# A blocked triangular inverse spread over two pipeline slots, with eight projection pieces a slot in place of twelve

## What was changed

Levels 2 and 4 of tile i stay in its own slot; levels 8 and 16 and the closing q32 and d32 move to the next slot, where that tile is c. The two halves run side by side in one slot: q2 with q8, u2 with u8, q4 with q16, u4 with u16. Chunk 1 of a tile (y1, x1, s1, o1) moves one slot later still, to tile p = s-2, so the walk has one slot more. L_T, L_T_off, U, U_T and Q get two buffers each. The 96 or 120 projection products of a slot are cut into eight pieces. ScalarE writes the kept part of the token shift straight into the mix, GpSimd adds to it in place, and the x_hi split, the scans and several own-token steps stand at other places of their engines' order. The diff is cut to its core: the shares, the order of the steps, and TensorE's slot.

```diff
-FILL_SHARES = (10, 10, 10, 10, 10, 10, 10, 10, 10, 10, 10, 10)
+FILL_SHARES = (15, 15, 15, 15, 15, 15, 15, 15)
...
-    steps = [("lora_w", e), ("lora_a", e), ("L", i), ("ak0", i), ("ak1", i), ("y0", c), ("bkT0", i), ("bkT1", i),
-             ("x00", c), ("x01", c), ("kk", e),
-             ("q2", i), ("s0", c), ("u2", i), ("y1", c), ("o0", own_c), ("q4", i), ("x10", c), ("x11", c), ("u4", i), ("q8", i),
-             ("s1", c and s < tiles), ("o1", own_c), ("mean", s == CONV + 1), ("var", s == CONV + 7), ("ar0", own_i), ("yT", own_y), ("u8", i), ("ar1", own_i), ("q16", i), ("vT", i),
-             ("rs", s % 2 and 0 <= (s + 3) // 2 < tiles // 2), ("bonus", own_i), ("u16", i), ("q32", i), ("d32", i)]
+    if s == tiles + 1:
+        return ["y1", "x10", "x11", "out0", "out1", "o1", "yT"]
+    steps = [("lora_w", e), ("lora_a", e), ("L", i), ("ak0", i), ("ak1", i),
+             ("q2", i), ("q8", c), ("y1", p), ("u2", i), ("u8", c), ("x10", p), ("x11", p),
+             ("q4", i), ("q16", c), ("kk", e), ("s1", p and s - 2 < tiles - 1), ("o1", own_p),
+             ("bkT0", i), ("bkT1", i), ("ar0", own_i), ("ar1", own_i), ("yT", own_y),
+             ("u4", i), ("u16", c), ("y0", c), ("mean", s == CONV + 1), ("var", s == CONV + 7),
+             ("q32", c), ("d32", c), ("vT", i), ("bonus", own_i),
+             ("x00", c), ("x01", c), ("s0", c), ("rs", s % 2 and 0 <= (s + 3) // 2 < tiles // 2), ("o0", own_c)]
...
-    first_slot, last_slot = -4, tiles + 1
+    first_slot, last_slot = -4, tiles + 2
...
-    LD = sb("L_T", [P, NH, QB])
-    LO = sb("L_T_off", [P, NH, QB])
-    U = sb("U", [P, NH, QB])
+    LD = sb("L_T", [P, 2, NH, QB])
+    LO = sb("L_T_off", [P, 2, NH, QB])
+    U = sb("U", [P, 2, NH, QB])
...
-            act.activation(keep[:, g % 2], raw[:, g % 2], ACT.Copy, scale=mq[:, o:o + 1])
+            act.activation(mix[:, m % 2, o], raw[:, g % 2], ACT.Copy, scale=mq[:, o:o + 1])
...
-            pool.tensor_tensor(out[:, 1:], past[:, b, 0:RB - 1], keep[:, b, 1:], ADD)
+            pool.tensor_tensor(out[:, 1:], out[:, 1:], past[:, b, 0:RB - 1], ADD)
...
+            fill(0)
+            level_q(2, i)
+            level_q(8, c)
+            if has_p:
+                form_y(1)
+            fill(1)
+            level_u(2, i)
+            level_u(8, c)
+            if has_p:
+                form_x(1)
+            fill(2)
+            level_q(4, i)
+            level_q(16, c)
+            if has_e:
...
+                ring.filled(last, ("kk", s))
+            if has_p:
+                form_state(1)
...
+            if has_i:
+                for ck in range(2):
...
+                    ring.filled(last, (f"bkT{ck}", s))
+            fill(3)
...
+            level_u(4, i)
+            level_u(16, c)
+            if has_c:
+                form_y(0)
...
+            fill(4)
+            off_q()
+            fill(5)
+            off_d()
...
+            fill(6)
+            if has_c:
+                form_x(0)
+            fill(7)
+            if has_c:
+                form_state(0)
```

More of the change, by code:

```diff
@@ L791, in out_bank @@
             return [acc[:, ct] for ct in range(2)]
-        return [ring[(f"out{ct}", tiles)][:] for ct in range(2)]
+        return [ring[(f"out{ct}", tiles + 1)][:] for ct in range(2)]
     def units_in(s):
@@ L1042, in slot @@
                 last.then_inc(rhs_ready, 1)
-            hook(2)
+            if s % 2 == 0 and 2 <= m < blocks:
+                split_x()
+            if ("rs", s) in ring.at and s > first_slot + 1:
+                squares((s + 3) // 2)
             hook(3)
[L1045 to L1068, removed]
+            if 0 <= u < OWN_TILES:
                 ring.wait_filled(act, ("yT", s))
@@ L1089, in slot @@
                 ring.drained(last, ("vT", s))
[L1090 to L1108, removed]
-            if own_tile(c):
-                act.wait_ge(cen_ready, c - first_own + 1)
-                if c > first_own:
-                    act.wait_ge(sq_summed, c - first_own)
-                act.activation(osq[:], O[:, c % 2], ACT.Square).then_inc(osq_ready, 1)
-            if s % 2 == 0 and 2 <= m < blocks:
-                squares(m)
+            hook(6)
+            if own_tile(c):
+                copy_out(0, s)
+            hook(7)
         act.wait_ge(c_loaded, 16 * n_consts)
@@ L1432, in own_steps @@
                 yield from normed_by_steps(u)
-            elif u == 1:
-                yield from normed(u)
-                for _ in range(4):
-                    yield
-                yield from scale_out(u - 1)
-            elif u == 2:
-                yield from normed(u)
-                yield
-                yield from scale_out(u - 1)
             else:
@@ L1446, in centre @@
             o = O[:, c % 2]
-            for ck in range(2):
-                ring.wait_drained(v, (f"o{ck}", s))
+            ring.wait_drained(v, ("o0", s - 1))
+            ring.wait_drained(v, ("o1", s))
             if c > first_own:
@@ L1549, in take_x @@
                                  (f"x{ck}{par}", s))
             def take_state(ck):
-                if c == tiles - 1 and ck == 1:
+                n = c - ck
+                if n == tiles - 1 and ck == 1:
                     return
@@ L1622, in form_A @@
                 v.tensor_tensor(A[:], chunked(k0[:]), W[:, :, :, 0:CH], MUL).then_inc(A_ready, 1)
-            level_q(2)
-            if has_c:
-                take_state(0)
-            tick()
-            hook(3)
-            tick()
-            level_u(2)
-            tick()
-            hook(4)
-            turn(2)
-            tick()
-            level_q(4)
-            tick()
-            if has_c:
+            if 0 <= u < OWN_TILES:
+                squares_summed(u)
+            if has_i:
+                v.wait_ge(LM_ready, i + 1)
+                if i >= 2:
+                    ring.wait_filled(v, ("q32", s - 1))
+                ring.wait_filled(v, ("L", s))
+                l = LD[:, i % 2]
+                ch.link(v.tensor_tensor(l, halves(("L", s))[:, 0], LM[:], MUL))
+                ch.link(v.tensor_tensor(odd_cols(U0T[:], 1), odd_cols(l, 1), odd_cols(over(cst("pair"), NH), 1), MUL))
+                ch.link(v.tensor_tensor(odd_cols(U0T[:], 1), odd_cols(U0T[:], 1), odd_cols(over(cst("eye"), NH), 1), ADD))
+                v.transpose(U[:, i % 2], U0T[:]).then_inc(turned_low, 1)
+                for par in range(2):
+                    rows = quad(par, 0)
+                    last = v.tensor_tensor(LO[rows, i % 2], halves(("L", s))[rows, 1],
+                                           bc(rhs[rows, i % 2].rearrange("p c a -> p (c a)"), QB), MUL)
+                ring.drained(last, ("L", s))
+                ring.wait_drained(v, ("L", s))
+                v.sem_inc(L_ready, 1)
@@ new lines, in slot @@
+            hook(0)
+            level_q(2, i)
+            level_q(8, c)
+            if has_i:
+                if has_p:
+                    ring.wait_filled(v, ("y1", s))
+                for par in range(2):
+                    ak = ring.whole((f"ak{par}", s))
+                    ring.wait_filled(v, (f"ak{par}", s))
+                    for ck in range(2):
+                        last = v.tensor_tensor(every_second(AS[half(ck), i % 2, ck], par), ak[half(ck)],
+                                               over(cst("before")[half(ck)], NP), MUL)
+                    ring.drained(last, (f"ak{par}", s))
@@ L1638, in slot @@
+            for b in range(NP):
+                scan(b)
+            hook(1)
+            level_u(2, i)
+            level_u(8, c)
+            turn(2, i)
+            turn(8, c)
+            if u >= 0:
+                tick()
+            if has_p:
                 take_x(1)
-            tick()
-            hook(5)
-            if s == -2:
+            if u >= 0:
+                tick()
+            hook(2)
+            if s == first_slot + 2:
                 v.wait_ge(hi_ready, 2)
                 v.tensor_tensor(xlo[:, 1], xt[:], xhi[:, 1].bitcast(F32), SUB).then_inc(lo_ready, 1)
-            tick()
@@ L1660, in slot @@
+            if has_p:
+                take_state(1)
+            if own_tile(i):
+                form_R(i)
+            if u >= 0:
+                tick()
+                tick()
+            hook(3)
+            level_u(4, i)
+            level_u(16, c)
+            turn(4, i)
+            turn(16, c)
+            for _ in steps if s >= first_own else ():
+                pass
             if own_tile(i):
                 mask_R(0, s)
-            level_q(16)
-            if own_tile(i):
                 mask_R(1, s)
@@ L1676, in slot @@
                 conv_taps(2)
+            hook(4)
             conv_step(s)
+            tick()
+            tick()
             if s == first_own - 1:
                 head_rates()
-            hook(10)
-            if own_tile(c):
-                centre(c, s)
-            hook(11)
+            for _ in steps:
+                pass
+            hook(5)
             level_d()
```

(132 more changed lines are left out.)

557 lines of the change are left out of this document (216 added, 341 removed).

## The computation

```python
h = rmsnorm(x, pre_g)                     # (4096, 1024)
p = h @ w_in                              # r, k, v, z, decay and rate inputs, and the conv group
ps = token_shift(p[..., :N_SHIFT], mu)    # p + (previous token - p) * mu
decay = exp(-exp(w_log)); a = sigmoid(a0 + ad @ a_up); kk = normalised k * k_k
def step(state, inp):                     # 8 heads of 64x64, one token after the other
    sa = einsum('bhvk,bhk->bhv', state, -kk_t)
    state = state * w_t[:, :, None, :] + sa[..., None] * (kk_t * a_t)[:, :, None, :] \
            + v_t[..., None] * k_t[:, :, None, :]
    y = einsum('bhvk,bhk->bhv', state, r_t)
...
y_rwkv = (group_norm(y) + bonus) * silu(z_r)
y_conv = silu(layer_norm(causal_conv(u * sigmoid(gt)))) * silu(z_c)
x = x + rmsnorm(concat([y_rwkv, y_conv]) @ w_out, post_g)
```

## Where the time went without the edit

| what | value |
| --- | --- |
| time, median of 3 runs | 1311.11 us (1310.79 to 1311.9) |
| profiled execution, its own time | 1305.21 us |
| its span on the slowest core | 1303.4 us |
| spans of the eight cores | 1292.7 to 1303.4 us |
| TensorE matmul busy | 1204.0 us (92%), 30884 instructions |
| TensorE weight load busy | 1064.2 us (82%) |
| VectorE busy | 880.5 us (68%) |
| ScalarE busy | 719.6 us (55%) |
| GpSimd busy | 596.9 us (46%) |
| chain that ended last | PE 69%, DVE 19%, issue 6%, ACT 5%, POOL 1%, DMA 1% |

### Profiler output for the unedited kernel

One profiled execution on the slowest core, in us unless ns is written; L12 is line 12 of the kernel. 1 busy time (PEld: TensorE's weight loads), 2 busy tenths in 40 slices (PEclk: granted clock), 3 DMA queues, 4 the chain that ended last, 5 costly groups with the idle time before them and its releaser, 6 DMA issues.

```text
span 1303.4 us, 68619 instructions; the slowest of 8 cores (1292.7 to 1303.4 us)
## 1 busy us (share of the span) xinstructions
PE 1204.0 (92%) x30884; PEld 1064.2 (82%) x30884; DVE 880.5 (68%) x1983; ACT 719.6 (55%) x1685; POOL 596.9 (46%) x872
## 2 busy tenths in 40 slices
PE   4999989999999999999999998999999999998897
PEld 3988988888888888888888888888888888986653
DVE  4899676778686867676666665776665657666542
ACT  4333367566566565655666665657666566545231
POOL 2444265464646464545363645363636364444011
PEclk8999989999999999999999999999999999999899
DMA  6424311020102020202010201010202020241101
GB/s 193 166 104 140 121 66 68 4 69 4 68 4 69 4 69 4 68 4 68 4 68 5 68 5 68 5 68 5 69 4 101 4 69 12 60 133 52 35 28 39
DMA packets 18707, 71.36 MB, mean 55 GB/s; under 512 B 2032, under 2 KB 2160, under 8 KB 16368
## 3 DMA queue, kind: packets, MB, share of 16 engines
q1 hardware_dynamic: 18416, 66.97, 15.1%
HBM read 61.72 MB, written 5.24 MB: 51 GB/s over the span
## 4 chain that ended last, share of the span: by engine, by line
PE 69%; DVE 19%; issue 6%; ACT 5%; POOL 1%; DMA 1%; DVEq 0%; SPq 0%; ACTq 0%; POOLq 0%
PE b_acc L1701 26%; PE b_banks L548 7%; PE b_banks L1823 6%; PE b_banks L1838 5%; PE b_banks L1807 5%; DVE b_X_V L1562 4%; PE b_banks L1885 2%; PE b_banks L1909 2%; PE b_acc L1750 2%; PE b_banks L1923 2%; PE b_acc L1738 2%; PE b_banks L2025 1%; DVE b_A_Ak L1530 1%; PE b_banks L1851 1%; PE b_banks L1864 1%
## 5 line engine op out<-in xcount | busy, mean ns | idle before, releaser
L1701 PE MATMUL b_acc<-b_x_hi,b_w_hi 128*128 128x256 f32 x1152 | 336.1, 292 | 4.5 <-DVE b_raw L1372 2.5
L1701 PE MATMUL b_acc<-b_x_hi,b_w_lo 128*128 128x256 f32 x1152 | 336.2, 292 | 0.0
L1701 PE MATMUL b_acc<-b_x_lo,b_w_hi 128*128 128x256 f32 x1152 | 334.5, 293 | 0.8 <-issue 0.8
L914 ACT ACTIVATE b_keep<-b_raw,b_mu 128x256 f32<-128x256 f32 x144 | 73.2, 508 | 284.8 <-DVE b_raw L1372 283.7
L1701 PEld LDWEIGHTS b_acc<-b_x_hi,b_w_hi 128*128 128x128 f32 x1152 | 219.0, 190 | 8.6 <-DVE b_raw L1372 2.9
L1701 PEld LDWEIGHTS b_acc<-b_x_hi,b_w_lo 128*128 128x128 f32 x1152 | 219.0, 190 | 5.8 <-issue 1.4
L1701 PEld LDWEIGHTS b_acc<-b_x_lo,b_w_hi 128*128 128x128 f32 x1152 | 217.9, 190 | 6.2 <-issue 1.6
L1147 POOL COPY b_carry<-b_raw 128x1 f32<-128x1 f32 x144 | 35.3, 245 | 291.5 <-ACT b_raw L915 290.4
L1218 POOL TENSOR_TENSOR b_k_mod<-b_k_mod,b_mix 128x512 f32<-128x512 f32 x32 | 41.3, 1290 | 176.9 <-DVE b_log_W L1539 174.4
L1372 DVE TENSOR_TENSOR b_raw<-b_acc,b_rs 128x256 f32<-128x256 f32 x144 | 60.2, 418 | 76.2 <-PE b_acc L1701 74.8
L1823 PEld LDWEIGHTS b_banks<-b_U,b_L_T 32*32 32x32 f32 x8192 | 81.6, 106 | 31.1 <-DVE b_U L1593 9.3
(11 more groups left out here) (224 smaller groups left out, 2896.8 us busy)
## 6 DMA issues: line engine op xcount, KB each, us to landing
b_xT<-in_xT_seen SPq DMA_DIRECT2D x16, 1024.0 KB, 4.9
b_xT<-in_x_seen SPq DMA_DIRECT2D x15, 1024.0 KB, 5.3
a_w<-in_w_units SPq DMA_DIRECT2D x20, 512.0 KB, 5.2
b_mix<-in_w_prefix SPq DMA_DIRECT2D x8, 576.0 KB, 5.7
a_xT<-in_xT_own SPq DMA_DIRECT2D x4, 544.0 KB, 7.9
own_mix<-a_mix SPq DMA_DIRECT2D x8, 256.0 KB, 2.3
b_ow_conv<-in_w_out SPq DMA_DIRECT2D x2, 1024.0 KB, 5.4
b_ow_gated<-in_w_out SPq DMA_DIRECT2D x2, 1024.0 KB, 5.0
```

Source lines behind the costliest of these rows:

```text
L914: act.activation(keep[:, g % 2], raw[:, g % 2], ACT.Copy, scale=mq[:, o:o + 1])
L1701: last = pe.matmul(pj[g % 2], w[:, o, kb], x[:, m % 2, kb], start=kb == 0 and n == first_term, stop=kb == KB - 1 and n == last_term)
```

## Measured

Run time went up by 10.3%.

The change made the kernel 10% slower: 1443.28 us (median of 4 runs, 1441.68 to 1462.27) against 1311.51 us, a ratio of 1.103 (95% interval 1.094 to 1.113).

The account below looks back on a forecast made before the run. The prediction took TensorE to bound the walk: 1311 us, less 18 for fewer pieces, less 20 for idle time, plus 2 for a longer end, gave 1275 us, with a range of 1248 to 1303 us.

Parts of the forecast that it names:

- TensorE bounds the walk: Between 620 and 1100 us TensorE is busy 452.4 of 480 us, VectorE 316.2; no arithmetic goes away.
- Four pieces less a slot: TensorE's changes between projection pieces and small products: about 0.15 us saved per piece less, about 18 us over some 30 slots.
- A third to a half of the idle time gone: TensorE's idle time in the walk, 1.8 us a slot: 0.7 us a slot would go, about 20 us.
- y for the new state: Largest named TensorE wait, L1562 to L1807, 10.2 us in 800; the change puts other steps between dependent pairs.
- two batches side by side let one VectorE delay serve both: In a slot, q and u of two tiles stand side by side; part of the 0.7 us a slot idle gain.
- The end, 2 us longer: Extra last slot has little work to hide latencies, but slots 30 and 31 have half as many levels in a row.
- The strongest way to slower: VectorE and GpSimd queues make a projection result wait for its bank every slot, 0.7 us more; slower by over 0.2%: 0.14.
- the rival's allowance for a longer end: Part of the slower case of about 1319 us: the kernel's end is longer by 5 us.

## Afterwards

### Why the prediction was wrong

The main cause of the measured outcome: TensorE ran out of instructions, and ran at half clock (the lower of its two levels, 1.2 in place of 2.4 GHz), in a slot whose small products had been drawn together. TensorE's instructions arrive in blocks of 256; its idle time at the borders of these blocks went from 20 to 85 us a core, and its time at half clock from 55 to 254 us, each microsecond of which costs about 0.38 us by a fit over the slots. In the middle of the walk that is 2.2 and 2.3 us of the 3.9 us by which a slot grew (32.3 to 36.2 us). The slots account for 107 of some 133 us, and the end behind the last full slot for another 24.

That the supply of instructions is at work is shown from both sides. Giving the changed kernel half the instructions in two of its levels (which alters those levels' result) took it from 1443.3 to 1310.8 us, where the same edit took the kernel before from 1311.8 to 1269.0 us only. Issuing two batches of small products twice in the kernel before, with nothing else moved, took it from 1312.4 to 1439.5 us, of which 49 us is the added work.

The prediction was 1275 us: 1311, less 18 for fewer pieces, less 20 for idle time, plus 2 for the end. Point by point:

- **TensorE bounds the walk, and only its idle time and its changes between pieces can pay.** Right as to the engine. It left out, at nothing and without a reason, two costs that TensorE had before in small: 26 stops a core at block borders, and 55 us at half clock. Both could be read from the trace of the kernel before: 6% of its chain was "issue", some of it inside batches, and the granted clock was 0.98.
- **Four pieces less a slot, about 18 us.** About right in size: the work of a slot fell by 0.5 us, some 15 us in all. The fit's work takes in all that was moved, not the pieces alone; cutting four pieces in two again, so that projections stood between the two batches of each pair, added 0.9 us a slot.
- **A third to a half of the idle time gone, about 20 us.** This is the step that failed. The wait it named, y for the new state, did go. But the idle time of TensorE rose from 1.6 to 3.9 us a slot. Away from block borders it stayed, 0.98 to 1.12 us a slot, because a new wait took the old one's place: x of a tile's first chunk waits 0.86 us for the copies of the inverse's last product, which stand on VectorE behind the row scales of the next block. At block borders, not thought of, it grew by 2.2 us a slot. The argument that two batches side by side let one VectorE delay serve both never asked how fast 128 small products use up instructions. They take 256, a whole block, in about 1.3 us, while the packet with the next block takes 1.0 us and TensorE goes on only 1.4 us after it has landed. In the kernel before, two borders lay over 2.9 us apart in 95% of the cases.
- **The clock, not in the sum.** The sum has no term for it, and it cost 2.3 us a slot (6.42 in place of 0.39 us at half clock).
- **The end, 2 us longer.** Missed as well: from the last batch that opens a full slot to the end of the kernel, the time rose from 135.8 to 159.8 us, 24 us. Of these, 10 us are idle time, and time at half clock rose by 19 us. With half the instructions in two levels of both kernels, the end was still 19.5 us longer in the new order, so most of it doesn't hang on these levels. How it divides between the extra slot's waits and the clock was not tested.
- **The strongest way to slower, 1319 us.** The direction was the measured one, the mechanism in the main not: VectorE and GpSimd queues would hold back a projection result, at 0.7 us more a slot. A wait behind VectorE's queue did appear, at another place (0.86 us, above), but all idle time away from block borders rose by 0.14 us a slot only. Moving the copies ahead of most of the steps that hold them back won 9 us in one run, in which that wait fell by 0.3 us a slot. Only the rival's allowance for a longer end (5 us) points the right way, and it too is small beside 24 us.

The clock is a loss of its own and not a mere echo of the stops. With the two batches of each pair set apart by projections, idle time at borders fell to 50 us a core, and half clock stayed at 6.8 us a slot (1457.1 us). What the traces show is where it falls: 5.5 of the 6.4 us lie between 15% and 65% of the slot, where the pairs of batches, y, x, s, the transposes and most of the stops stand. With more of the projections there and the pairs apart, half clock in that part fell to 1.9 us, and it rose from 0.7 to 3.4 us in the late part, in which the projections had become few and x waited 2.3 us; the time was the same (1442.8 us). The Trainium skill, "TensorE: Matmul & The Clock Gate", section "HAM oscillation — how this bites in real kernels", describes a kernel whose clock falls at each wait between its groups of matmuls; the falls here, in a kernel whose matmuls are busy 88% of the span, agree in kind.

What stays open: how much of the half clock would go if the stops at borders alone went, and what in the crowded part brings the clock down. The run that removed most of both also shortened the batches by 1.5 us a slot, so it doesn't set them apart. Nor did any mend bring the new order back to the old time with its full computation: the best, three edits together (pairs set apart, more projections in the crowded part, the copies ahead), took 1433.1 us.

### What to carry to other kernels

Before small products are drawn together, count instructions as well as time: a burst of 64 products of 16 columns with their weight loads is 128 instructions in 0.7 us, and TensorE needs longer work between such bursts, not only to hide other engines' delays but to be fed. Stops put down to "issue" inside a batch, where no semaphore stands, are the mark of it; see whether they lie 256 instructions or a multiple of it apart. A stop called "issue" at the start of a batch can be a true wait that the profile doesn't name, as that of x for the copies. A gain read from idle time must also be weighed where the pieces will stand: projections moved to where the small products are thickest did mend the clock there, but the thin part of the slot gave it all back. And a pipeline that is one slot longer can pay at its end, here 24 us: look at the end by itself, as a slot's mean doesn't show it.

### What the runs showed of the hardware

- A block of TensorE's instructions is 16,384 bytes, its packet takes about 1.0 us, and TensorE goes on about 1.4 us after it has landed. Of blocks used up in under 3 us of work, 93% were followed by a stop of over 0.3 us in the kernel after and 84% in the kernel before with two batches doubled, but 26% in the kernel before itself, whose blocks are seldom much shorter. Of the blocks under 2.4 us in the kernel after, 215 of 230 were.
- Of products with 32x32 weights on all four 32-row groups, 32 of 32 columns are cheaper than 64 of 16 columns: 0.38 us a batch in place of 0.66 us. By the fit, a slot with four such batches is 1.2 to 1.5 us shorter in work.
- A microsecond at half clock costs about 0.38 us here by the fit (0.3 to 0.42 over all kernels), and not the 0.5 that it would cost if all work took twice as long. The rows agree: wholly at half clock, a piece of twelve projections takes 2.86 us in place of 1.60, and two batches of 64 small products in a row 1.84 us in place of 1.29.
